# Transposing transfers for the second norm, eight PSUM banks for the first values, and 22 unused products in the head of a decoder block

**Profiler page.** One profiled execution on the slowest core, in us unless ns is written; L12 is line 12 of the kernel. 1 busy time (PEld: TensorE's weight loads), 2 busy tenths in 40 slices (PEclk: granted clock), 3 DMA queues, 4 the chain that ended last, 5 costly groups with the idle time before them and its releaser, 6 DMA issues.

```text
span 995.8 us, 18586 instructions; the slowest of 8 cores (993.2 to 995.8 us)
## 1 busy us (share of the span) xinstructions
PE 939.4 (94%) x5152; PEld 414.4 (42%) x5152; DVE 690.3 (69%) x1049; ACT 557.6 (56%) x765; POOL 28.7 (3%) x56
## 2 busy tenths in 40 slices
PE   1479999999999999999999999999999999999998
PEld 1234444444444434343434344444444444444443
DVE  1157959767857898987778788967645666665557
ACT  4068899899898998888888841441231111111110
POOL 4000000000000000000000000000000000000000
PEclk9679999999999999999999999999999999999999
DMA  9997202200632163155555577054054051300013
GB/s 182 167 211 169 86 2 43 44 1 1 149 72 56 63 164 66 28 86 85 86 85 86 85 161 243 20 88 83 2 85 80 6 86 25 61 1 2 23 76 157
DMA packets 15647, 80.09 MB, mean 80 GB/s; under 512 B 1728, under 2 KB 1856, under 8 KB 9920
## 3 DMA queue, kind: packets, MB, share of 16 engines
q0 software_dynamic: 7488, 50.33, 29.6%
q1 hardware_dynamic: 8064, 28.56, 8.3%
HBM read 118.73 MB, written 8.39 MB: 128 GB/s over the span
## 4 chain that ended last, share of the span: by engine, by line
PE 89%; DMA 4%; issue 2%; DVE 2%; ACT 2%; POOL 0%; DVEq 0%; ACTq 0%; SPq 0%; POOLq 0%
PE ps L1076 22%; PE ps L1064 22%; PE ps L999 8%; PE ps L1093 6%; PE ps L969 5%; PE ps L1043 5%; PE ps L1087 5%; PE ps L1124 4%; PE ps L1107 4%; DMA arena<-w_ada 3%; PE ps L986 3%; PE ps L1128 1%; PE ps L953 1%; DMA arena<-x 1%; PE ps L976 1%
## 5 line engine op out<-in xcount | busy, mean ns | idle before, releaser
L1076 PE MATMUL ps<-arena 128*128 128x512 bf16 x1024 | 228.7, 379 | 2.0 <-DVE arena L1415 2.0
L1064 PE MATMUL ps<-arena 128*128 128x512 bf16 x1024 | 228.9, 379 | 0.3 <-issue 0.3
L1442 DVE TENSOR_TENSOR arena<-arena 128x1024 bf16<-128x1024 f32 (+3 forms) x160 | 169.5, 1060 | 46.5 <-ACT arena L1249 45.6
L1222 ACT ACTIVATE arena<-ps 128x512 f32<-128x512 f32 x96 | 57.3, 597 | 242.8 <-PE ps L1064 242.8
L1234 ACT ACTIVATE arena<-ps 128x1024 f32<-128x1024 f32 (+3 forms) x160 | 143.4, 896 | 35.8 <-PE ps L1128 23.4
L1415 DVE TENSOR_TENSOR arena<-arena 128x512 bf16<-128x512 f32 x128 | 88.6, 692 | 98.6 <-ACT arena L1222 94.9
L1242 ACT ACTIVATE arena<-arena 128x1024 bf16<-128x1024 f32 (+3 forms) x160 | 148.9, 931 | 9.8
L1249 ACT ACTIVATE arena<-ps 128x1024 f32<-128x1024 f32 (+3 forms) x160 | 142.3, 889 | 16.0 <-PE ps L1093 15.2
L1076 PEld LDWEIGHTS ps<-arena 128*128 128x128 bf16 x1024 | 98.3, 98 | 122.7 <-issue 7.6
L1064 PEld LDWEIGHTS ps<-arena 128*128 128x128 bf16 x1024 | 98.5, 98 | 117.2 <-issue 3.1
L1422 DVE TENSOR_TENSOR arena<-ps,arena 128x512 f32<-128x512 f32 x128 | 88.4, 691 | 36.4 <-PE ps L1076 34.7
(11 more groups left out here) (92 smaller groups left out, 640.4 us busy)
## 6 DMA issues: line engine op xcount, KB each, us to landing
arena<-w_ff POOLq DMA_DIRECT2D x28, 1024.0 KB, 15.5
arena<-w_ada POOLq DMA_DIRECT2D x12, 1024.0 KB, 10.5
arena<-x SPq DMA_DIRECT2D x16, 512.0 KB, 7.1
out<-arena SPq DMA_DIRECT2D x15, 512.0 KB, 2.6
arena<-x SPq DMA_DIRECT2D x3, 2048.0 KB, 19.2
arena<-w_in POOLq DMA_DIRECT2D x4, 1024.0 KB, 56.6
arena<-w_out SPq DMA_DIRECT2D x8, 512.0 KB, 4.4
arena<-w_in POOLq DMA_DIRECT2D x4, 512.0 KB, 29.8
```

The costliest lines, as they stand in the source:

```text
L1064: last = pe.matmul(bank(BANK[g]), lhsT=ring[base + h][:, kc % 4, ffc * 128:(ffc + 1) * 128], rhs=h2T[t][:, kc, :], start=kc == 0, stop=kc ...
L1076: last = pe.matmul(bank(BANK[g]), lhsT=gT[s % 2][:, ffc, tbi * 128:(tbi + 1) * 128], rhs=ring[base + 2 + h][:, ffc % 4, fh * 512:(fh + 1) ...
L1442: dve.tensor_tensor(out=a_v[n % NA][:, :, qlo:512], in0=u_v[n % 4][:, :, qlo:512], in1=r_v[n % 2][:, :, qlo:512], op=ALU.mult).then_inc(v_ ...
```

**Old kernel.**

| | before |
|---|---|
| median of 3 runs | 997.18 us (996.5 to 997.4) |
| the profiled execution | 997.44 us, span 995.8 us on core 5 |
| spans of the 8 cores | 993.2 to 995.8 us |
| mean granted clock of the cores | 0.984 to 0.991 |
| TensorE busy | 939.4 us (94%) |
| VectorE busy | 690.3 us (69%) |
| ScalarE busy | 557.6 us (56%) |
| chain that ended last | TensorE 89%, DMA 4%, issue 2%, VectorE 2%, ScalarE 2% |

**Task.**

```python
D_MODEL, BATCH, SEQ = 1024, 8, 2048; SB_HEADS, SB_HEAD_DIM = 8, 64; D_FF = 4096
mod = jax.nn.silu(c) @ w_ada + b_ada
shift1, scale1, gate1, shift2, scale2, gate2 = jnp.split(mod, 6, axis=-1)
h = rms_norm(x, norm1_g) * (1 + scale1) + shift1
b_gate, c_gate, u, q, k, v = jnp.split(h @ w_in, IN_SPLITS, axis=-1)   # 512 columns each
y_conv = b_gate * causal_depthwise_conv(c_gate * u, conv_w)            # 3 taps
q = rms_norm(q per head, q_norm_g); k = rms_norm(k per head, k_norm_g)
y_attn = stick_breaking_attention(q, k, v)
#   z = q k^T / 8; a = exp(log_sigmoid(z) + sum over later s of log(1 - sigmoid(z))); o = a v
mix = concat(rms_norm(y_conv, conv_out_g), rms_norm(y_attn, attn_out_g))
x = x + gate1 * (mix @ w_out)
h2 = rms_norm(x, norm2_g) * (1 + scale2) + shift2
x = x + gate2 * (square(relu(h2 @ w_ff1)) @ w_ff2)
```

**Change tried.** Tiles 1, 2 and 3 of the second norm are no longer transposed on TensorE. SyncE issues, for each block of 128 rows of xn2, a transfer with transpose that writes its place in h2T, and VectorE and ScalarE modulate h2T in place. GpSimd loads the ff weights of the second half of the ring only when all twelve transposing transfers have landed. The scheduler may give the value products of tile 0 any of the eight banks, until the last of them is done. TensorE multiplies 16 times a weight block and a row block whose product nobody reads, ahead of its wait for ada chunk 1, and 6 more times behind it; the second halves of the q and k products then wait for each modulated row block on its own. Four priorities of the scheduler take other values (QFIRST, AGE_D, AGE_S, LOOK). The first norm has a like path (TURN1), which is empty here.

```diff
...
 ADA_HEAD = (2, 0, 3, 1)
 ADA_MID = (6, 7, 8, 9, 4, 5, 11, 10)
 GATE = (4, 5, 10, 11)
+TURN1 = ()
+TURN2 = (1, 2, 3)
 
 
 def on_act(task):
...
 def filler():
 
     conv = lambda t: [("C", t, j, p, h) for j in range(4) for p in range(3) for h in range(2)]
-    norm = lambda t: [("T", t, kc) for kc in range(8)]
+    norm = lambda t: [("T", t, kc) for kc in range(8)] if t not in TURN1 else []
     qk = lambda t, m: [("Q", t, m, 0), ("Q", t, m, 1), ("Q", t, 4 + m, 0), ("Q", t, 4 + m, 1)]
     val = lambda t, m: [("V", t, m, 0), ("V", t, m, 1)]
     out = lambda t: [("O", t, tbi, fh, p) for tbi in range(4) for fh in range(2) for p in range(2)]
-    norm2 = lambda t: [("N", t, kc) for kc in range(8)]
+    norm2 = lambda t: [("N", t, kc) for kc in range(8)] if t not in TURN2 else []
     f1 = lambda s: [("F1", s, ffc, h) for ffc in range(8) for h in range(2)]
     f2 = lambda s: [("F2", s, tbi, fh, h) for tbi in range(4) for fh in range(2) for h in range(2)]
 
...
 PAIR = True
 NA = 3
 MASK = False
+FIRST8 = ("V", 0, 0, 1)
 LATE1 = None
 LATE2 = 0
-QFIRST = 4
+QFIRST = 2
 ALIAS = False
 
 
...
 
 
 HOLD = 0.0
-AGE_A, AGE_D, AGE_S = 0, 1, 10
-LOOK = 30
+AGE_A, AGE_D, AGE_S = 0, 0.5, 16
+LOOK = 25
 CUT = 24
 
 
...
         done(s, 0.0)
 
     def banks():
-        if ("P", ("Q", 0, 7, 1)) not in fin:
+        if ("P", FIRST8) not in fin:
             return range(8)
         out = [5, 6, 7]
         if ("A", ("AU", NU - 1)) in fin:
...
         for tbi in range(4):
             sp.wait_ge(v_ev, VEV[("F2", 3, tbi, 1)])
             sp.dma_start(out=out_d[tbi * 128:(tbi + 1) * 128, :], in_=x1[0][tbi]).then_inc(st_out0, 16)
+        for t in TURN2:
+            sp.wait_ge(p_o, NU)
+            for b in range(4):
+                sp.wait_ge(v_ev, VEV[("NN", t, b)])
+                sp.dma_start(out=h2T[t][:, :, b * 128:(b + 1) * 128], in_=xn2[t][:, b, :], transpose=True).then_inc(ld_turn2[t][b], 16)
         for t in range(1, 4):
             for tbi in range(4):
                 if (t, tbi) == (3, 3):
...
             w2_load(q, 1, 3)
 
         pool.wait_ge(p_fill, last_of(("O",), (3,)))
+        for t in TURN2:
+            for b in range(4):
+                pool.wait_ge(ld_turn2[t][b], 16)
         w1_load(0, 0, 4)
         w1_load(0, 1, 5)
         w2_load(0, 0, 6)
...
 
         def h_ready(t, hs=(0, 1)):
             if t:
-                pe.wait_ge(v_ev, max(VEV[("T", t, kc)] for h in hs for kc in range(4 * h, 4 * h + 4)))
+                pe.wait_ge(v_ev, max(VEV[("TM" if t in TURN1 else "T", t, kc)] for h in hs for kc in range(4 * h, 4 * h + 4)))
             else:
                 if 0 in hs:
                     pe.wait_ge(v_ev, max(VEV[("T", 0, kc)] for kc in (1, 3)))
                     pe.wait_ge(a_ev, max(AEV[("T", 0, kc)] for kc in (0, 2)))
                 if 1 in hs:
                     pe.wait_ge(v_ev, max(VEV[("TM", 0, kc)] for kc in range(4, 8)))
+
+        def keep_busy(dst, count):
+
+            for _ in range(count):
+                pe.matmul(dst, lhsT=win[3][:, 0, 0:128], rhs=hT[0][:, 0, :], start=True, stop=True)
 
         def fill(task):
             k = task[0]
...
                     if t == 0:
                         pe.wait_ge(ld_win[f], 16)
                 else:
-                    h_ready(t, (1,))
-                    if t == 0:
+                    if t:
+                        h_ready(t, (1,))
+                    else:
                         pe.wait_ge(ld_winb[f], 16)
                 for kc in range(4 * h, 4 * h + 4):
+                    if t == 0 and h == 1:
+                        if (it, kc) == (0, 4):
+                            pe.wait_ge(v_ev, VEV[("A", 1)])
+                            keep_busy(bank(BANK[("A", 1)]), 6)
+                        pe.wait_ge(v_ev, VEV[("TM", 0, kc)])
                     last = pe.matmul(bank(BANK[g]), lhsT=win[f][:, kc, it % 4 * 128:it % 4 * 128 + 128], rhs=hT[t % 2][:, kc, :], start=kc == 0, stop=kc == 7)
                 if h == 1:
                     last.then_inc(p_fill, 1)
...
                 pe.wait_ge(v_scb, 9)
                 if ci in ADA_HEAD:
                     wv = wa_head[ci]
+                    if ci == ADA_HEAD[3]:
+                        keep_busy(bank(BANK[task]), 16)
                     pe.wait_ge(ld_wah[ci], 16)
                 else:
                     wv = wa
...
                 act.activation(out=sm(SM_RS2 + col, 2), in_=sm(SM_SS2 + col, 2), func=AF.Exp, scale=-0.5).then_inc(a_ev, 1)
             if k == "N":
                 t, kc = task[1:]
-                act.wait_ge(p_fill, FILL[task])
                 act.wait_ge(v_ev, VEV[("AF",)])
-                if t == 3:
-                    act.wait_ge(v_a, NU)
-                act.activation(out=h2T[t][:, kc, :], in_=bank_bf(BANK[task]), func=AF.Identity, scale=sm(SM_A2 + kc), bias=sm(SM_S2 + kc)).then_inc(a_ev, 1)
+                if t in TURN2:
+                    for b in range(4):
+                        act.wait_ge(ld_turn2[t][b], 16)
+                else:
+                    act.wait_ge(p_fill, FILL[task])
+                    if t == 3:
+                        act.wait_ge(v_a, NU)
+                act.activation(out=h2T[t][:, kc, :], in_=h2T[t][:, kc, :] if t in TURN2 else bank_bf(BANK[task]), func=AF.Identity, scale=sm(SM_A2 + kc), bias=sm(SM_S2 + kc)).then_inc(a_ev, 1)
             if k == "F1":
                 n = F1S.index(task)
                 act.wait_ge(st_out0, 16 * 4)
...
                 t, tbi = task[1:]
                 dve.wait_ge(a_ev, AEV[("NR", t, tbi // 2)])
                 if t:
-                    dve.wait_ge(p_fill, FILL[("N", t - 1, 7)])
+                    if t - 1 in TURN2:
+                        dve.wait_ge(ld_turn2[t - 1][tbi], 16)
+                    else:
+                        dve.wait_ge(p_fill, FILL[("N", t - 1, 7)])
                     dve.wait_ge(st_out0, 16 * 4)
                 dve.tensor_scalar_mul(out=xn2[t][:, tbi, :], in0=x1[t][tbi], scalar1=sm(SM_RS2 + 4 * t + tbi)).then_inc(v_ev, 1)
             if k == "N":
                 t, kc = task[1:]
-                dve.wait_ge(p_fill, FILL[task])
+                if t in TURN2:
+                    for b in range(4):
+                        dve.wait_ge(ld_turn2[t][b], 16)
+                else:
+                    dve.wait_ge(p_fill, FILL[task])
                 dve.wait_ge(v_ev, VEV[("AF",)])
                 if t == 0:
                     dve.wait_ge(p_fill, last_of(("Q", "V", "C"), (3,)))
-                dve.tensor_scalar(out=h2T[t][:, kc, :], in0=bank_bf(BANK[task]), scalar1=sm(SM_A2 + kc), scalar2=sm(SM_S2 + kc), op0=ALU.mult, op1=ALU.add).then_inc(v_ev, 1)
+                dve.tensor_scalar(out=h2T[t][:, kc, :], in0=h2T[t][:, kc, :] if t in TURN2 else bank_bf(BANK[task]), scalar1=sm(SM_A2 + kc), scalar2=sm(SM_S2 + kc), op0=ALU.mult, op1=ALU.add).then_inc(v_ev, 1)
             if k == "F1":
                 s, ffc = task[1:3]
                 e, n = VEV[task], F1S.index(task)
...
```

More of the change, by code:

```diff
@@ L151, in took @@
             return {"AU": 0.065, "AL": 0.107, "AR": 0.05}[k] + 0.836e-3 * 2 * (512 - qlo_of(t[1]))
+        if k == "N" and t[1] in TURN2:
+            return 0.5
         return {"X": 0.97, "XR": 0.49, "T": 0.68, "Q": 0.5, "QB": 0.575, "QE": 0.535, "RS": 0.5, "NS": 0.97, "NR": 0.5, "N": 0.68, "F1": 0.5}[k]
+    if k == "N" and t[1] in TURN2:
+        return 0.25
     if k == "VA":
@@ L255, in plan @@
                 op("D", ("TM", t, kc), ("A", x), ("D", ("A", 1)))
-        hT = lambda t, hs=(0, 1): [("D", ("TM", t, kc)) if t == 0 and kc > 3 else ("A" if on_act(("T", t, kc)) else "D", ("T", t, kc)) for h in hs for kc in range(4 * h, 4 * h + 4)]
+        hT = lambda t, hs=(0, 1): [("D", ("TM", t, kc)) if t == 0 and kc > 3 or t in TURN1 else ("A" if on_act(("T", t, kc)) else "D", ("T", t, kc)) for h in hs for kc in range(4 * h, 4 * h + 4)]
         if k == "Q":
@@ L328, in plan @@
                 op("D", x[:-1], ("P", x), ("D", ("A", 10)), ("D", ("A", 11)))
+    for t in TURN1:
+        for kc in range(8):
+            op("D", ("TM", t, kc), *[("M", ("turn1", t, b)) for b in range(4)])
+    for t in TURN2:
+        for kc in range(8):
+            op("A" if on_act(("N", t, kc)) else "D", ("N", t, kc), *[("M", ("turn2", t, b)) for b in range(4)])
     for t in range(4):
         for b in range(4):
-            op("D" if t else "A", ("X", t, b), ("M", ("x", t, b)), ("P", ("T", t - 1, 7)) if t else None)
+            op("D" if t else "A", ("X", t, b), ("M", ("x", t, b)), (("M", ("turn1", t - 1, b)) if t - 1 in TURN1 else ("P", ("T", t - 1, 7))) if t else None)
             op("D", ("XN", t, b), ("A", ("XR", t, b // 2)))
@@ L338, in plan @@
         for b in range(4):
-            op("D", ("NN", t, b), ("A", ("NR", t, b // 2)), ("P", ("N", t - 1, 7)) if t else None, ("M", ("out", 0)) if t else None)
```

(46 more changed lines are left out.)

**Outcome.** The edit saved 1.1% of the run time.

| | before | after |
|---|---|---|
| median | 997.14 us (996.5 to 997.4, 4 runs) | 985.72 us (984.44 to 986.35, 4 runs) |
| ratio to before | | 0.9885, 95% interval 0.9868 to 0.9902 |
| the profiled execution | 997.44 us, span 995.8 us (core 5) | 986.12 us, span 984.6 us (core 4) |
| TensorE busy | 939.4 us | 928.0 us |

The change takes 11.4 us off. The prediction was 987.0 us, range 981 to 993. All medians in this document are of executions in which no die ran at a lower clock; the others, up to 1,171 us long, are left out, though the expectations of the last two runs still count them (9.6 and 7.9 us where this document has 9.2 and 7.4).

A forecast was written before the change was run, and what follows sets the result against it. The prediction took TensorE to bound the kernel nearly everywhere (939.4 of 995.8 us busy), except the head up to about 73 us. Its sum was 997.2 - 4 (tail) - 6 (head) = 987 us, range 981 to 993.

The forecast's parts named there:

- The 96 transposes at 56 ns are 5.4 us on TensorE's own path: Ahead of the second matmuls: 96 gap-free transposes leave TensorE and take 5.4 us off its path.
- The transfers bring 1.5 us of new wait, so the tail gives 4 us: Between the scaled rows and F1: transfer latency adds 1.5 us of wait, leaving a net gain of 4 us.
- the tail: The part with the second norm's transposes and the ff products, forecast to gain 4 us net.
- the case that was to make the kernel slower: Transfers over 15 us per tile stall F1 on three tiles, losing 5 to 6 us each: 1003 us.
- Unused products keep the clock up, and the chain starts 3 us earlier: Around the last ada chunk: 22 products keep 2.4 GHz; with the finer waits, ScalarE's chain gains about 3 us.
- the head: The start of the kernel, up to about 73 us, forecast to gain about 6 us.
- one core's row: Behind the last ada chunk: the first 12 q products took 5.2 us and would take 2.6.
- The finer waits hide part of 2.4 us behind the modulation: In the head: finer waits hide part of a 2.4 us wait, counted within the 3 us for ScalarE's chain.
- Eight banks let the value products fill idle time, 4 us less 1: In the head: value products fill TensorE's idle, half-clock stretch of 1.6 + 3.0 + 0.4 us; 4 us counted, less 1.
- The cost that the prediction allowed for: In the head with eight banks: 1 us taken off for chains and weights that then come too late.
- The new priorities count for nothing: In the attention stage: the scheduler's new priorities were counted as no gain.
- The sum was 4 + 6: Whole kernel: 4 us from the tail and 6 us from the head, taken from 997.2 us, give 987 us.

The follow-up runs named there:

- the last two runs: The changed kernel with LOOK alone back at 30: 993.6 us; the kernel before with only the transposing transfers and the finer waits: 989.09 us.

**Why the prediction came out right, and which of its steps did not.**

The main cause of the 11.4 us is that 96 transposes left TensorE where it is the bound. With the transposing transfers alone, the kernel took 989.09 us against 997.17 us; with them alone taken out of the changed kernel it took 993.12 us against 985.72 us. So they are worth 7.4 to 8.1 us. The rest, about 3.4 us, comes from the eight banks for the first values, and only together with the new LOOK, the scheduler's limit on how far behind the first open task of its list it may take one.

- **The 96 transposes at 56 ns are 5.4 us on TensorE's own path.** Right. Behind attention the engine had no gaps to hide them in.
- **The transfers bring 1.5 us of new wait, so the tail gives 4 us.** Wrong in sign. Each of the twelve transfers landed 3.2 us after its issue (5.0 at most). The four of tile 1 had landed at 643.2 us and their in-place passes ended at 648.4 us, and the first ff products (F1) of tile 1 began at 648.74 us, where the output products ended. The other eight landed by 665.0 us, under F1. So the case that was to make the kernel slower, over 15 us of transfers in a row for a tile, did not come up. What the sum left out was the waits that stood around the transposes: TensorE waited for VectorE to clear a bank for the last of them and for the last F1 block behind them. From one step's start (the second ff products, F2, of the last step of tile 0) to the end were 389.9 us before and 382.5 us after. The second is 1,752 products (152 output, 768 F1, 832 F2) at 0.2158 us each, 378.1 us, and 4.4 us from there to the last instruction. The stretch now has nothing to give but products.
- **Unused products keep the clock up, and the chain starts 3 us earlier.** Wrong. Without them the kernel took 985.23 us, no more than with them. The clock step itself does happen, but on five of eight cores: there the granted clock was 1.00 between 49 and 54 us, while on the other three it was 0.89, 0.66 and 0.77. The way from the products of the head's last ada chunk to the first per-head sum took 4.4 to 6.1 us on five cores, and 7.5 to 7.8 us on three, no less than before (6.8 to 7.5). Six of the products also stand in that way themselves. The prediction took one core's row (12 products in 5.2 us, 2.6 at the full clock) as a gain for all. Nor does the gain last: in the median of eight cores the products brought the first scores forward by 0.8 us and the last by 0.3 us, and the slowest core was one whose clock they had kept up. The Trainium skill says in TensorE: Matmul & The Clock Gate, Part 1, that the throttled state is the default and activity releases it. The cores agree in part: after a wait of 5.3 us the clock was near half on core 0 without the products (0.57), and with them it was 1.00 on core 4 and 0.66 on core 1.
- **The finer waits hide part of 2.4 us behind the modulation.** Not seen. With the finer waits and the transfers alone, the first scores came at 71.8 us (median of eight cores), as before.
- **Eight banks let the value products fill idle time, 4 us less 1.** Right in mechanism and nearly in size. With three banks again the kernel took 990.32 us, 4.6 us more; against the kernel with the transfers alone (989.09 us), adding banks and priorities gave 3.9 us (985.23 us without products). The first per-head sum and the first scores are 17.03 us apart on every core, 18.9 to 19.3 before, and 12 more value products are done by then. The cost that the prediction allowed for is there too: TensorE waits 1.0 us for VectorE's copies of the values and, on the profiled core, 0.9 us for w_in.
- **The new priorities count for nothing.** Wrong, and the largest miss. With the old four the changed kernel took 994.93 us, with the old LOOK alone 993.6 us. That is slower than the transfers without the banks (989.09 us): under the old LOOK the eight banks lose what they should bring, and more. Eight banks change the first tasks a little; with LOOK at 30, the scheduler then ends in another order for some 200 tasks, and the stretch from the first to the last scores grows from 501.7 to 509.9 us. With LOOK at 25 only 10 tasks differ from the order before. So the new value does not speed up attention, it keeps the old order. Why that other order loses 8 us stays open; 5.7 us of them are idle time of TensorE (18.8 us against 13.1), and among its waits between 90 and 400 us are 2.2 us for the attention weights from VectorE, against 0.2 us.

The sum was 4 + 6. The runs give about 8 + 3.4: the tail was forecast too small by 4 us, the head too large by 2.6 us. That the time came out within 1.3 us of the forecast is in part luck, since the two misses nearly cancel.

On the transfers, the Trainium skill, in DMA: Bandwidth & Descriptors, DMA Transpose (X-bar), asks for 2-byte data and for SyncE or ScalarE as issuer. The trace is in line with both: the transfers move bf16 rows, and SyncE issues them.

**What to carry to other kernels.**

Where an engine has no gaps, price what leaves it by the stretch, not by the instructions: count the products in it, multiply by their spacing, and what is left over are the waits and restarts that go with the work removed (here 2 us on top of 5.4). A part that works through the clock has to be read on all cores before it is counted, and followed to the end of the kernel on the slowest of them, which sets the time. And where a scheduler fixes the order, compare its order before and after: a small edit at the start can move 200 tasks later on, and a parameter that seems cosmetic can be what prevents it.

**What the runs showed of the hardware.**

- A transposing transfer of 128 rows of 1,024 bf16 from SBUF to SBUF took SyncE 1.25 us to issue and landed 3.2 us after it (3.0 to 5.0), with no wait of TensorE between 600 us and the end of the profiled core's span.
- The same 16 products, ahead of the same wait, left the granted clock between 49 and 54 us at 1.00 on cores 2, 3, 4, 6 and 7 and at 0.89, 0.66 and 0.77 on cores 0, 1 and 5 of one execution.
- A short fall of the clock in attention (0.91 between 165 and 185 us) stood on seven of eight cores before and on one in the changed kernel. Before, the way from the first to the last scores was 504.1 to 504.4 us on the seven and 502.5 us on the eighth.
